# Gates, V rows and samples' chains some slots later in a slot-ordered expert stage

### Which function is being tuned?

```python
def mla_sample(...):                      # per sample
    ckv_all = concat([cache_ckv[pages].reshape(past, D_LATENT), ckv_i])
    k = mla_keys(ckv_all, kpe_all, w_uk, g_k)      # keys are RMS-normed per head
    sc = einsum('qhd,khd->hqk', qi, k) * scale
    p = softmax(sc)
    o_lat = einsum('hqk,kc->qhc', p, ckv_all)
    return einsum('qhc,chv->qhv', o_lat, w_uv)

def peer_ffn(...):                        # 8 heads x 16 experts for each token
    ids, g = ...                          # product-key search, softmax
    act = gelu(einsum('thkd,td->thk', u_tab[ids], hb))
    return einsum('thk,thkd->td', g * act, v_tab[ids])
```

### Which lines change?

The gates are applied, and the V rows gathered and added, ten slots behind U and not six. Behind slot `TAIL` the distance shrinks by one each four slots until it is six again, so two V rows fall into one slot there. The samples' chains start nine slots behind their last page and not five; the chain of the last sample stays at five.

```diff
--- before.py
+++ after.py
@@ -1742,8 +1742,8 @@
 
 GS = 4
 UR, VR, NPG = 7, 7, 24
-LAG, BEHIND = 6, 6
-PAGE_LAG = 5
+LAG, TAIL_LAG = 10, 6
+PAGE_LAG, LAST_PAGE_LAG = 9, 5
 PACED = 12
 FIRST_PAGE, PAGE_SPAN = 62, 376
 UNITS, PARTS = TT * PH, 16
@@ -1953,10 +1953,18 @@
         for g, x in enumerate(page_slot):
             for j in range(3):
                 bank_at.setdefault(x + j, []).append((g, j))
-        end = [page_slot[(q + 1) * NT - 1] + PAGE_LAG for q in range(TS)]
+        end = [page_slot[(q + 1) * NT - 1] + (PAGE_LAG if q < TS - 1 else LAST_PAGE_LAG) for q in range(TS)]
         ending = lambda x, behind: [q for q in range(TS) if end[q] + behind == x]
         TAIL = end[-1] + 20
-        XEND = NSLOT + EXTRA + LAG + 8
+        XEND = NSLOT + EXTRA + TAIL_LAG + 8
+        catching_up = lambda y: min(max(y // GS - TAIL // GS, 0), LAG - TAIL_LAG)
+        v_slot = [y + LAG - catching_up(y) for y in range(NSLOT + EXTRA)]
+        rows_of, weighed_at = {}, {}
+        for y in range(NSLOT + EXTRA):
+            rows_of.setdefault(v_slot[y], []).append(y)
+        for g in range(NSLOT // GS):
+            weighed_at.setdefault(v_slot[g * GS] - 1, []).append(g)
+        finished_at = [v_slot[(t + 1) * SL - 1] for t in range(TT)]
 
         def parts_at(x):
 
@@ -1967,12 +1975,12 @@
 
         def rows_at(x):
 
-            late = VR - 4 + BEHIND
+            late = VR - 4 + LAG
             if late <= x < late + 5:
                 return ()
             if late + 5 <= x < late + 10:
                 return (VR - 4 + 2 * (x - late - 5), VR - 4 + 2 * (x - late - 5) + 1)
-            return (x - BEHIND,) if x >= BEHIND else ()
+            return rows_of.get(x, ())
 
         exps_at = {PARTS * (i - 2) + PARTS // 2 + 9: i for i in range(2, UNITS)}
         exps_at[4] = 1
@@ -2079,7 +2087,7 @@
             pool.memset(newpad[:, :, :], NEG).then_inc(zeroed, 1)
             for tile in (oT_s, mT_s, h2T_s):
                 pool.memset(tile[:, :, :], 0.0).then_inc(zeroed, 1)
-            for x in range(NSLOT + EXTRA + BEHIND):
+            for x in range(v_slot[-1] + 1):
                 if x == TAIL + 8:
                     hold(weighed, TS)
                     pool.memset(q_wide[:, :, :, :], 0.0).then_inc(wide_zeroed, 1)
@@ -2241,8 +2249,8 @@
                     for k in range(KL):
                         last = pe.matmul(psO[:, k * H:(k + 1) * H], o_raw[:, k * P:(k + 1) * P], sel[:, :], start=True, stop=True)
                     last.then_inc(o_turned, 1)
-                if NSLOT <= x - LAG < NSLOT + EXTRA:
-                    expert_row(x - LAG - NSLOT)
+                if NSLOT <= x - TAIL_LAG < NSLOT + EXTRA:
+                    expert_row(x - TAIL_LAG - NSLOT)
                 if x in page_at:
                     g = page_at[x]
                     if g + 1 < PAGES:
@@ -2447,10 +2455,10 @@
                         act.wait_ge(u_used[(x - 1) % UR], (x - 1) // UR + 1)
                         act.wait_ge(x1_stored[t % 2], 16 * (t // 2 + 1))
                         act.dma_start(h2[:, t % 2, :], D_["x1"][t]).then_inc(x1b_in, 16)
-                    if x == (t + 1) * SL + LAG + 2:
+                    if x == finished_at[t] + 3:
                         act.wait_ge(y_made, t + 1)
                         act.dma_start(outs["y_p"][0, t * P:(t + 1) * P, :], h2[:, t % 2, :]).then_inc(y_stored, 16)
-                    if x == (t + 1) * SL + LAG + 12 and t + 2 < TT:
+                    if x == finished_at[t] + 13 and t + 2 < TT:
                         act.wait_ge(y_stored, 16 * (t + 1))
                         act.dma_start(h2[:, t % 2, :], D_["h2"][t + 2]).then_inc(h2_in, 16)
 
@@ -2666,27 +2674,25 @@
                         dve.wait_ge(spread_s, 1)
                         dve.tensor_tensor_reduce(u[:, r, :], u[:, r, :], pair[0][:, :, :].rearrange("p c n -> p (c n)"), 1.0, 0.0, ALU.mult, ALU.add,
                                                  coef_s[:, k:k + 1]).then_inc(u_used[r], 1)
-                if x >= GS + 1 and (x - GS - 1) % GS == 0:
-                    g = (x - GS - 1) // GS
+                for g in weighed_at.get(x, ()):
                     half, at = g * GS // SL % 2, g * GS % SL
-                    if g < NSLOT // GS:
-                        dve.wait_ge(gelued, g + 1)
-                        if at % TK == 0:
-                            dve.wait_ge(found, PARTS * (g * GS // TK + 1))
-                        dve.tensor_tensor(coef[:, half, at:at + GS], coef[:, half, at:at + GS], gate[:, g * GS // SL, at:at + GS], ALU.mult).then_inc(weighted, 1)
+                    dve.wait_ge(gelued, g + 1)
+                    if at % TK == 0:
+                        dve.wait_ge(found, PARTS * (g * GS // TK + 1))
+                    dve.tensor_tensor(coef[:, half, at:at + GS], coef[:, half, at:at + GS], gate[:, g * GS // SL, at:at + GS], ALU.mult).then_inc(weighted, 1)
                 if NSLOT <= x - GS - 1 < NSLOT + EXTRA and (x - GS - 1) % GS == 0:
                     k = x - GS - 1 - NSLOT
                     dve.wait_ge(gelued_s, k // GS + 1)
                     then(dve.tensor_tensor(coef_s[:, k:k + GS], coef_s[:, k:k + GS], gate_half[:, k:k + GS], ALU.mult))
                     dve.tensor_tensor(coefs[:, k:k + GS, :], mine[:, :].unsqueeze(1).to_broadcast([P, GS, TS]),
                                       coef_s[:, k:k + GS].unsqueeze(2).to_broadcast([P, GS, TS]), ALU.mult).then_inc(weighted_s, 1)
-                y = x - LAG
-                if 0 <= y < NSLOT:
-                    if y % GS == 0:
-                        dve.wait_ge(weighted, y // GS + 1)
-                    add(y)
-                    if y % SL == SL - 1:
-                        finish(y // SL)
+                for y in rows_of.get(x, ()):
+                    if y < NSLOT:
+                        if y % GS == 0:
+                            dve.wait_ge(weighted, y // GS + 1)
+                        add(y)
+                        if y % SL == SL - 1:
+                            finish(y // SL)
             dve.wait_ge(gate2s_in, 16)
             for c in range(2):
                 cols = slice(c * 512, (c + 1) * 512)
```

### What does the profiler show before the change?

The page is one execution under the profiler, slowest core; times in us unless marked ns, Lnnn a source line. Parts: engine busy times, 40 slices in busy tenths (PEclk is TensorE's granted clock), DMA queues, the critical chain, the costliest instruction groups (busy, mean ns, idle before and its releaser), DMA issues.

```text
span 2670.1 us, 36609 instructions
## 1 busy us (share of the span) xinstructions
PE 2258.4 (85%) x11625; PEld 1594.3 (60%) x11625; DVE 2157.4 (81%) x4126; ACT 897.6 (34%) x3509; POOL 1391.3 (52%) x1212
## 2 busy tenths in 40 slices
PE   5999997997998998597999999999999989974132
PEld 3999996885446874344665656665666656552020
DVE  3775786996555324897999999999999989999797
ACT  3331102234144002211544544555454535440110
POOL 1121332223001112576777777777777767777685
PEclk8998998898989999797999999999999989995566
DMA  6334676537004657999999999999999999999997
GB/s 204 96 84 124 194 219 179 135 96 229 16 1 134 205 171 286 365 395 397 401 404 362 403 406 400 357 399 396 395 390 393 397 385 406 359 399 356 401 402 290
DMA packets 384718, 776.48 MB, mean 291 GB/s; under 512 B 49481, under 2 KB 199066, under 8 KB 384489
## 3 DMA queue, kind: packets, MB, share of 16 engines
q0 software_dynamic: 154736, 563.00, 54.9%
q1 hardware_dynamic: 208506, 186.51, 22.3%
q10 hardware_dynamic: 21284, 24.63, 3.0%
HBM read 744.85 MB, written 29.37 MB: 290 GB/s over the span
## 4 chain that ended last, share of the span: by engine, by line
DVE 25%; PE 14%; DMA 10%; issue 8%; SPq 3%; POOL 1%; ACT 1%; POOLq 0%; DVEq 0%; ACTq 0%
DVE mix_pair L2567 12%; DVE mix_u L2663 9%; PE mix_pair L2193 8%; DMA mix_v<-in_peer_v,mix_ids 3%; PE mix_pair L2140 2%; DMA chs_keys<-in_peer_keys 2%; DMA pag_kpe<-in_cache_kpe 2%; DMA all_shared<-in_peer_keys 2%; SPq L2002 1%; POOL mix_v L2101 1%; DMA keep_x<-mix_sc 1%; PE mix_pair L2172 1%; DMA mix_v<-in_peer_v,mix_ids_half 1%; SPq L2067 1%; PE mix_pair L2237 1%
## 5 line engine op out<-in xcount | busy, mean ns | idle before, releaser
L2193 PE MATMUL mix_pair<-pag_wx,pag_ckvT 128*128 128x384 f32 (+3 forms) x3072 | 959.8, 462 | 2.4 <-ACT mix_raw L2398 2.1
L2101 POOL DMA_INDIRECT mix_v<-in_peer_v,mix_ids x512 | 640.0, 1250 | 211.7 <-issue 165.3
L2193 PEld LDWEIGHTS mix_pair<-pag_wx,pag_ckvT 128*128 128x128 f32 x3072 | 566.7, 192 | 280.0 <-issue 12.4
L2567 DVE SCALAR_TENSOR_TENSOR mix_pair<-mix_v,mix_coef,mix_pair 128x1024 f32<-128x1024 f32 x508 | 649.3, 1278 | 28.2 <-DMA mix_v<-in_peer_v,mix_ids 19.7
L2094 POOL DMA_INDIRECT mix_u<-in_peer_u,mix_ids x512 | 540.9, 1056 | 228.2 <-issue 151.3
L2663 DVE CUSTOM_DVE_ANT_0 mix_u<-mix_u,mix_h 128x1024 f32<-128x1024 f32 x512 | 618.1, 1207 | 9.9 <-DMA mix_u<-in_peer_u,mix_ids 8.0
L2396 ACT ACTIVATE mix_pair<-mix_pair 128x128 f32<-128x128 f32 x1024 | 269.8, 264 | 395.1 <-PE mix_pair L2193 394.7
L386 POOL CAST inp_w_hi<-inp_w 128x1024 fp32r<-128x1024 f32 x73 | 112.3, 1538 | 378.3 <-DMA inp_w<-in_w_in 301.9
L2396 ACT ACTIVATION_READ_ACCUMULATOR mix_pair<-mix_pair 128x1 f32 x1024 | 191.5, 187 | 0.0
L386 POOL CAST mrg_w_hi<-mrg_w 128x1024 fp32r<-128x1024 f32 x24 | 28.9, 1204 | 304.9 <-DMA mrg_w<-in_w_br_a 270.5
L352 PE MATMUL stp_ps<-inp_h_hi,inp_w_hi 128*128 128x260 f32 x512 | 148.8, 291 | 16.0 <-DVE inp_w_lo L346 10.3
(11 more groups left out here) (538 smaller groups left out, 4052.0 us busy)
## 6 DMA issues: line engine op xcount, KB each, us to landing
inp_w<-in_w_in SPq DMA_DIRECT2D x72, 512.0 KB, 4.4
pag_ckv<-in_cache_ckv SPq DMA_DIRECT2D x80, 256.0 KB, 14.8
mrg_w_ada<-in_w_ada SPq DMA_DIRECT2D x16, 1024.0 KB, 5.8
all_shared<-in_cache_ckv SPq DMA_DIRECT2D x48, 256.0 KB, 15.5
chs_wq<-in_peer_wq SPq DMA_DIRECT2D x11, 1024.0 KB, 17.4
keep_proj<-stp_out ACTq DMA_DIRECT2D x32, 260.0 KB, 3.4
ada_w_ada<-in_w_ada SPq DMA_DIRECT2D x4, 2048.0 KB, 9.2
stp_st<-in_state_ssm POOLq DMA_DIRECT2D x8, 1024.0 KB, 7.3
```

The costliest lines, as they stand in the source:

```text
L2101: pool.indirect_dma_start(v[:, y % VR, :], None, v_rows, bass.IndirectOffsetOnAxis(at, 0)).then_inc(v_in[y % VR], 16)
L2193: last = pe.matmul(to, ckvT[:, g % 2, k, :], wx[:, k, lo:hi], start=(k == 0), stop=(k == KL - 1))
L2567: dve.scalar_tensor_tensor(acc, v[:, r, :], c, acc, ALU.mult, ALU.add).then_inc(v_used[r], 1)
```

### How fast was the old version?

| what | before |
|---|---|
| median of 3 runs | 2660.51 us |
| profiled execution | 2671.81 us, span 2670.1 us |
| 1400 to 2350 us (950 us): TensorE busy | 911.57 us |
| 1400 to 2350 us: VectorE busy | 916.43 us |
| 1400 to 2350 us: DMA share, rate | 1.00 to 1.02, 384 to 394 GB/s |
| 2450 to 2550 us: VectorE busy | 76.03 of 100 us |
| V rows added (508) | 1278 ns each |
| U dot products (512) | 1207 ns each |

### What was expected?

It took TensorE and VectorE, both nearly full over the pages, to set the pace. Stands of +66 us, less about 16 for VectorE's lead and about 5 of chain waits, gave net +45: 2705 us, range 2640 to 2745.

### Did it help?

Change in run time: +3.3%.

The kernel after takes 2746.83 us (median of 9 runs, 2738.28 to 2758.41) where the kernel before took 2660.66 us beside it (10 runs). The ratio is 1.0328, with a 95% interval of 1.0307 to 1.0348: about 86 us slower. The profiled execution has a span of 2757.9 us, 87.8 us more than before.

A forecast was written before the change was run, and what follows sets the result against it.

The forecast's parts named there:

- TensorE would stand at seven refills: At seven sample boundaries: later-freed page buffers cut TensorE work before the needed reload from 16.8 to 5.0 us.
- each stand would be about 11 us: At seven sample boundaries: 15.7 us median landing against 5.0 us of work; 9.5 us more each, +66 us.
- the condition named for a faster end: At refills: first four pages land within some 7 us, stalls stay small, gelu waits vanish; about 2640 us, faster chance 0.22.
- the longest wait before, 11.3 us: TensorE's page-load waits before: 22.1 us less this longest, over seven boundaries, taken as about 1.5 us each.
- VectorE would end the pages some six slots ahead: In the pages' stage: running further ahead of the gelu, VectorE ends them some six slots early, about 16 us gained.
- some 5 us of TensorE's waits for the chains would go: TensorE's waits on the samples' chains: some go when the chains start four slots later, about 5 us gained.
- the waits for the gelu are worth removing: VectorE beside the pages: the change can remove most of its 39.8 us of waits for gated coefficients.
- TensorE's own work would take no longer: Pages' stage: 8.05 us of TensorE per page when nothing holds it, no instruction added; no term for slower matmuls.

### Why the prediction had the direction and not the size

The forecast was 2705 us, 45 us more than before; the kernel took 2746.83 us, 86 us more. The main cause of the measured 86 us: the samples' chains were moved four slots back, and with them the product that frees a sample's sixteen page buffers. The reload of the first four pages that are needed then comes too late, and TensorE stands at seven refills, 103.7 us in all where it stood 22.1. Moving the chains alone gave 2745.36 us; keeping the rest of the change and putting the chains back gave 2653.38 us, against 2660.3 us for the kernel before. With the chains moved half as far the kernel took 2701.75 us. Of the 41 us that the forecast lacked, some 16 are stands that were sized too small, 16 are a lead of VectorE that did not come, and 8 are a term that it did not have, slower matmuls behind the stands.

**That TensorE would stand at seven refills because a deeper chain frees the buffers later: right.** The prediction read 16.8 us of TensorE work between the freeing product and the turn that needs the reload, and expected 5.0 us after the change. The trace after has 5.1 us there.

**That each stand would be about 11 us, 9.5 us more than before, 66 us in all: too small.** The prediction took the median landing of one load, 15.7 us, less some 5 us of work. A refill is not one load: at one refill read from the trace the sync queue starts 0.8 us after the product, needs until 6.5 us after it to ask for the last part of the fourth page, and the turn came 17.8 us after the product. So the condition named for a faster end, four pages landed within some 7 us, did not hold. The stands average 103.7 / 7 = 14.8 us, the longest of them 23.9. The plainer sum was in the rows before: each refill lost about 16.8 - 5.0 = 11.8 us of cover and most had none to spare, since TensorE already waited at six of the seven. Seven times 11.8 is 82.6 us, and the waits grew by 103.7 - 22.1 = 81.6 us.

**That the longest wait before, 11.3 us, was left out of the refills: wrong.** The prediction took it off without a reason. It is a refill too, the one ahead of which the sync queue loads 2 MB of other weights. Counted in, the same sum gives 7 x 11 - 22.1 = 55 us and not 66: this error hid a part of the one above. The kernel before, first TensorE at that refill, then the sync queue:

```profile
2157.30 4.55 PE L2193 MATMUL mix_pair<-pag_wx,pag_ckvT 128*128 128x384 f32 x16
2173.12 1.11 PE L2172 MATMUL mix_pair<-all_ident,pag_ckv 128*128 128x128 f32 x4 [11.27 <-DMA pag_kpe<-in_cache_kpe]
```

```profile
2144.95 0.39 SPq L2048 DMA_DIRECT2D mix_sc<-in_w_uv  x1
2146.10 0.34 SPq L2030 DMA_DIRECT2D pag_ckv<-in_cache_ckv  x1
...
2152.18 3.14 SPq L2031 DMA_DIRECT2D pag_kpe<-in_cache_kpe  x1
```

The last rope load of the group is issued at 2152.18, and the turn starts 20.9 us later.

**That VectorE would end the pages some six slots ahead and win back 16 us: wrong.** From the last page to the end the kernel takes 287.5 us after and 287.2 us before, so no lead was carried out of the pages. When the last page was squared VectorE had begun 438 of its dot products, where it had begun 437 before the change: one slot ahead, not six. The lag of the gates frees VectorE from one wait on ScalarE, the gelu; other steps bind it to the same two engines. In the changed kernel it waits 90.2 us at the last step of the chains, whose TensorE part stands behind the refill. With that step moved six slots back the time was 2749.50 us, no better, and VectorE waited 84.6 us for an exponential of the search instead.

**That some 5 us of TensorE's waits for the chains would go: about right, and small.** TensorE's four waits for the chains (maximum, its spread, the sums, the share) were 14.7 + 20.4 + 12.4 + 7.6 = 55.1 us from 1200 to 2600 us before and are 12.6 + 13.5 + 15.9 + 6.9 = 48.9 us from 1200 to 2700 us after.

**That the waits for the gelu are worth removing: hardly.** VectorE's 39.8 us of them go with the lag alone (the chains left in place), and the kernel gains 0.26%, some 7 us. Both engines were as full as before: in that kernel TensorE is busy 1004.51 of the 1038.30 us of the pages, and VectorE's idle time there fell only from 33.6 to 23.9 us, as its waits for V rows and in the search grew.

**That TensorE's own work would take no longer: left out, and it cost 8 us.** Over the pages' stage, before and then after (window, its length, TensorE's busy us and instructions, granted clock, DMA share, GB/s):

```profile
1333.30:2382.90 1049.60, 1009.07 (x3962) 0.98 1.01 391
```

```profile
1336.50:2470.40 1133.90, 1017.36 (x3961) 0.95 0.98 363
```

As many matmuls, but for one record, took 1017.36 - 1009.07 = 8.3 us more. Behind one stand the slower matmuls were measured at 2.8 us (told below). Before the change three of the six turns that waited were slow as well (1.08 to 1.12 us, where a turn takes 0.60), after it all seven are; four more at 2.8 us would make some 11 us, an estimate from that one stand.

So the sum should have read +82 for the stands, -6 for the chains, +8 for the slower matmuls and nothing for VectorE's lead: 84 us, where the pages' stage grew by 84.3.

### What carries over to other kernels?

When a step that frees buffers is moved, count the consumer's work between the freeing step and the first use of the refill, and compare it with the time of the whole refill (issue of all loads that the first use waits for, and landing), not with one load's landing. If the consumer already waits there a little, the cover is used up, and what is taken from it is lost at each refill: here 11.8 us of cover at each of seven refills, and 81.6 us of waits. A longer lag on one dependency gives an engine a lead only as far as its next dependency on the same engines allows: here one slot of the six expected.

### What did the runs show of the hardware?

Behind the stands TensorE does not start at its full clock. Windows of TensorE around one refill of the kernel after (window, its length, busy us and instructions, granted clock, DMA share, GB/s):

```profile
1764.00:1770.00 6.00, 6.00 (x24) 1.00 0.99 339
1770.00:1783.00 13.00, 0.33 (x3) 0.68 1.03 387
1783.00:1786.00 3.00, 3.00 (x9) 0.50 1.05 398
1786.00:1789.00 3.00, 3.00 (x7) 0.59 1.04 395
1789.00:1792.00 3.00, 3.00 (x15) 1.00 1.04 392
```

And its timeline from there:

```profile
1782.91 1.11 PE L2180 MATMUL mix_pair<-all_ident,pag_ckv 128*128 128x128 f32 x4 [12.68 <-DMA pag_kpe<-in_cache_kpe]
...
1784.03 7.52 PE L2201 MATMUL mix_pair<-pag_wx,pag_ckvT 128*128 128x384 f32 x16
```

The same work in the same kernel at a granted clock of 1.00, ahead of the stand:

```profile
1748.28 0.60 PE L2180 MATMUL mix_pair<-all_ident,all_shared 128*128 128x128 f32 x4
1748.71 0.27 PE L2184 MATMUL mix_pair<-all_ident,pag_kpe 128*128 128x128 f32 x1
1748.82 5.33 PE L2201 MATMUL mix_pair<-pag_wx,pag_ckvT 128*128 128x384 f32 x16
```

Busy until 1770 us, TensorE then stood until 1783. It came back at a granted clock of 0.50, the level of 1.2 GHz, and was back at 1.00, 2.4 GHz, from 1789 on, after it had been busy again. The turn took 1.11 us where it takes 0.60, and 16 matmuls of a page 7.52 us where they take 5.33. From the start of the turn to the end of these matmuls it is 8.64 us (1782.91 to 1791.55) where it was 5.87 (1748.28 to 1754.15), so this stand cost 2.8 us beyond its own length. Behind all seven stands the turn took 1.11 or 1.12 us. The Trainium skill, "TensorE: Matmul & The Clock Gate" (What's actually happening), gives these two levels for an engine that was idle and one that was busy, and the windows agree.

The DMA rate was lower in the longer stage: over the pages it is 391 GB/s before and 363 GB/s after. The time of the rope loads from issue to landing fell too, from 15.7 to 12.1 us in the median, and a refill was late all the same.
